# A SwiGLU block of a decoder kernel, run in two parts of 1024 tokens with its weights read twice

### Which function is being tuned?

```python
D_MODEL, BATCH, SEQ, D_FF = 1024, 8, 2048, 2816
...
        mixed = (ga * y_a + gb * y_b) @ w_o[l]
        x = x + gt1[:, None, :] * mixed

        # ---- channel-mixing sub-layer: dense SwiGLU ----
        h2 = _modulate(_rmsnorm(x, norm2_g[l]), sh2, sc2)
        gu = h2 @ w_gu[l]
        f_g, f_u = jnp.split(gu, 2, axis=-1)
        ffn = (jax.nn.silu(f_g) * f_u) @ w_down[l]
        x = x + gt2[:, None, :] * ffn

    return _rmsnorm(x, final_g)
```

### What does the change do?

The FFN runs chunks 0 and 1 first and then chunks 2 and 3: all 22 gate-up tiles of a part, then its 8 down units per chunk, each with 22 matmuls over all hidden tiles in one PSUM group. The weights of gate-up and down are therefore loaded once per part, through the same four slots; the last four down weights go into the space of the normed activations. The squares of the last norm are added up on VectorE, and one matmul with ones sums each chunk over the partitions. The norms of chunks 0 and 1 lie in the second part's gate-up stage. Chunk 3's down units, norm and stores run in two pieces of 256 tokens; its gain is multiplied in ahead of the sum on ScalarE, and the last piece's 8 scalings are shared by VectorE (5) and GpSimd (3) and stored in four transfers on two queues.

```diff
-FGROUPS = [(0, 4), (4, 10), (10, 16), (16, 22)]
+PIECES = {0: ((0, 512),), 1: ((0, 512),), 2: ((0, 512),), 3: ((0, 256), (256, 256))}
...
-O_AB, O_SG, O_OT = M + 16384, M + 81920, M + 16384
-O_N2, O_N2SQ = M + 94208, M + 86016
+O_AB, O_SG, O_OT, O_OT3 = M + 16384, M + 81920, M + 102400, O_H + 22528
+O_N2, O_N2SQ, O_SUMB = M + 94208, M + 86016, M + 61440
 O_H1, O_H2, O_CF = M + 61568, M + 109824, M + 102400
-NWR, NOT = 4, 8
+NWR, NOT = 4, 4
...
+    loads = [(k + sfx, i) for sfx in ("", "b") for (k, n0, n1) in (("w8", 11, 22), ("wd", 0, 8)) for i in range(n0, n1)]
+    place = {"n": 2}
+
+    def next_load():
+
+        n = place["n"]
+        if n < len(loads) - 4:
+            s.append(("load",) + loads[n] + ("CDAB"[n % 4],))
+        if n == len(loads) - 5:
+            s.extend([("load",) + loads[n + 1 + i] + ("H%d" % i,) for i in range(4)])
+        place["n"] += 1
...
+    def gu(j, r):
+        s.append(("gu", j, r))
+        if j % 2 == 1 and r % 2 == 1:
+            next_load()
...
     pipeline(wo, "sq2", "st2", "h2")
-    gu(0, 0, 0)
-    gu(0, 1, 0)
-    s.extend([("h2", 2, k) for k in range(KD)])
-    left, one = appliers("h2", 3)
-    for n, (j, r) in enumerate([(0, 1), (1, 1), (2, 0), (3, 0), (2, 1), (3, 1), (0, 2), (1, 2)]):
-        gu(0, j, r)
-        if n == 1:
-            s.append(("st2", 3))
-        elif n > 1:
-            one()
-            if n >= 6:
-                one()
-    while left:
-        one()
-
-    def gu_stage(g):
-        j0, j1 = FGROUPS[g]
-        if g == 0:
-            o = [(j, r) for r in range(NR) for j in (0, 1)] + [(j, r) for j in range(2, j1) for r in range(NR)]
-        else:
-            o = [(j, r) for j in range(j0, j1) for r in range(NR)]
-        for (j, r) in o:
-            if (j, r) not in gu_done:
-                gu(g, j, r)
-
-    def down_load(g):
-        for half in range(2):
-            s.append(("load", "wd", 2 * g + half, next_slot()))
-
-    def down(g):
-        down_load(g)
-        for m in range(KD):
-            for r in range(NR):
-                s.append(("dn", g, m, r))
-
-    gu_stage(0)
-    gu_stage(1)
+    rest = [("h2", 2, k) for k in range(KD)] + [("st2", 3)] + [("h2", 3, k) for k in range(KD)]
+    for j in range(22):
+        for r in (0, 1):
+            gu(j, r)
+            if rest:
+                s.append(rest.pop(0))
     while not gt["fin"]:
         gt_step()
-    down(0)
-    gu_stage(2)
-    down(1)
-    gu_stage(3)
-    down(2)
-    down_load(3)
-
-    def last(r, after):
+
+    def down(m, r, p=0):
+        s.extend([("dn", m, r, p), ("sqf", r, m, p)])
+
+    for m in range(KD):
+        down(m, 0)
+        down(m, 1)
+        next_load()
+    rest = [("out", 0, k, 0) for k in range(KD)] + [("out", 1, k, 0) for k in range(KD)]
+    for j in range(22):
+        for r in (2, 3):
+            gu(j, r)
+            if j == 0:
+                s.append(("stf", r - 2, 0))
+            elif rest:
+                s.append(rest.pop(0))
+    for m in range(KD):
+        down(m, 2)
+    rest = [("out", 2, k, 0) for k in range(KD)]
+    for p in (0, 1):
         for m in range(KD):
-            s.append(("dn", 3, m, r))
-            after()
-
-    pipeline(last, "sqf", "stf", "out")
-    s.extend([("out", 2, k) for k in range(KD)])
-    s.append(("stf", 3))
-    s.extend([("out", 3, k) for k in range(KD)])
+            down(m, 3, p)
+            if m == 1:
+                s.append(("stf", 3, 0) if p else ("stf", 2, 0))
+            elif m > 1 and rest:
+                s.append(rest.pop(0))
+                if rest:
+                    s.append(rest.pop(0))
+        s.extend(rest)
+        rest = [("out", 3, k, p) for k in range(KD)]
+    s.append(("stf", 3, 1))
+    s.extend(rest)
     return s
...
+_uses = [(("w8" + sfx, 11 + q), ("gv", 2 * q + 1, r)) for q in range(11) for sfx, r in (("", 1), ("b", 3))]
+LAST_USE = dict(_uses + [(("wd", m), ("dn", m, 1, 0)) for m in range(KD)])
+_fl = [t[1:] for t in ORDER if t[0] == "load" and (t[1], t[2]) not in LOAD_AFTER and t[1] in ("w8", "wd", "w8b", "wdb")]
+for _k, _i, _s in _fl:
+    if _s[0] == "H":
+        LOAD_AFTER[_k, _i] = [("gv", 21, 3)]
+    else:
+        _all = [t[1:] for t in ORDER if t[0] == "load" and t[3] == _s]
+        LOAD_AFTER[_k, _i] = [LAST_USE[_all[_all.index((_k, _i, _s)) - 1][:2]]]
 BG = [(h, n, q) for h in (0, 1) for n in range(16, 40) for q in (0, 1)]
 SC_SLOT = "EAB"
...
     outT3 = out_d.rearrange("(k p) t -> p k t", p=128)
+        slot.update({"H%d" % i: bfap(O_H + i * 5632, 2816) for i in range(4)})
...
-        abuf = [bfap(O_AB + g * 24576, 6 * S) for g in range(2)]
+        abuf = bfap(O_AB, 22 * 2 * TU)
+        sqx, total, totalb = ring32(O_N2SQ, 2), ring32(O_N2SQ + 4096, 2), [bfap(O_SUMB + i * 1024, TU) for i in range(2)]
+        otile3 = f32ap(O_OT3, 8 * 256)
         sg, otile = ring32(O_SG, 2), ring32(O_OT, NOT)
         bank = [ps[:, b * TU:(b + 1) * TU] for b in range(8)]
...
+        def ff(j, r):
+            return abuf[:, (j * 2 + r % 2) * TU:(j * 2 + r % 2 + 1) * TU]
...
+            def gu(j, r):
+                key = ("w8" if r < 2 else "w8b", 11 + j // 2)
+                s, blk = SLOT_OF[key], (j % 2) * 2
+                w.wait_ge(*at(*key))
                 wait_h(r, "h2")
                 group(next_bank(("gg", j, r)), w8(s, blk, r), ("gg", j, r))
                 group(next_bank(("gv", j, r)), w8(s, blk + 1, r), ("gv", j, r))
 
-            def down(g, m, r):
-                j0, j1 = FGROUPS[g]
-                i = 2 * g + m // 4
-                out = next_bank(("dn", g, m, r))
-                w.wait_ge(*at("wd", i))
-                for j in range(j0, j1):
+            def down(m, r, p):
+                c0, n = PIECES[r][p]
+                key = ("wd" if r < 2 else "wdb", m)
+                out = next_bank(("dn", m, r, p))
+                w.wait_ge(*at(*key))
+                for j in range(22):
                     w.wait_ge(*at("ff", j, r))
-                group(out, [(slot[SLOT_OF["wd", i]][:, kk * 512 + (m % 4) * 128: kk * 512 + (m % 4 + 1) * 128],
-                             tile(abuf[g % 2], kk, r)) for kk in range(j1 - j0)], ("dn", g, m, r))
+                group(out[:, 0:n], [(slot[SLOT_OF[key]][:, j * 128:(j + 1) * 128], ff(j, r)[:, c0:c0 + n]) for j in range(22)], ("dn", m, r, p))
+
+            def stat_f(r, p):
+                c0, n = PIECES[r][p]
+                out = take(6, ("stf", r, p))
+                w.wait_ge(*at("total", r, p))
+                group(out[:, 0:n], [(ones_d, totalb[r % 2][:, c0:c0 + n])], ("stf", r, p))
 
             for t in ORDER:
...
+            def square_f(r, k, p):
+
+                c0, n = PIECES[r][p]
+                cols = slice(c0, c0 + n)
+                w.wait_ge(*at("xdn", k, r, p))
+                if k > 0:
+                    i = n_sq["i"] % 2
+                    n_sq["i"] += 1
+                    if i in old_sq:
+                        w.wait_ge(*at("added", *old_sq[i]))
+                    else:
+                        w.wait_ge(*at("mm_st2", 3))
+                    old_sq[i] = (r, k, p)
+                    dst = sqx[i]
+                else:
+                    dst = total[r % 2]
+                    w.wait_ge(*at("mm_st2", 3))
+                    if r > 1:
+                        w.wait_ge(*at("total", r - 2, 0))
+                e.activation(out=dst[:, cols], in_=xk(k, r)[:, cols], func=AF.Square).then_inc(*sig_of("square_a", ("sqf", r, k, p)))
+                if r == 3:
+                    w.wait_ge(*at("sqf", r, k, p))
+                    e.activation(out=xk(k, r)[:, cols], in_=xk(k, r)[:, cols], func=AF.Identity, scale=vcol(C_GF + k)).then_inc(
+                        *sig_of("gained", ("xg", k, p)))
+
+            def rstd_f(r, p):
+                c0, n = PIECES[r][p]
+                to = rstdn[r % 2][:, c0:c0 + n]
+                w.wait_ge(*at("mm_stf", r, p))
+                if r > 1:
+                    w.wait_ge(*at("ot", r - 2, 7, 0))
+                else:
+                    w.wait_ge(*at("xn", r + 2, 7))
+                e.activation(out=to, in_=bank[6][:, 0:n], func=AF.Ln, bias=vcol(C_EPSR)).then_inc(
+                    *sig_of("rstd", ("lnvstf", r, p), ("freed", "stf", r, p)))
+                w.wait_ge(*at("lnvstf", r, p))
+                e.activation(out=to, in_=to, func=AF.Exp, scale=-0.5).then_inc(*sig_of("rstd", ("rsstf", r, p)))
+
+            def store_last(q):
+                for k in (2 * q, 2 * q + 1):
+                    w.wait_ge(*at("ot", 3, k, 1))
+                e.dma_start(out=outT3[:, 2 * q:2 * q + 2, 3 * TU + 256:4 * TU],
+                            in_=otile3[:, q * 512:(q + 1) * 512].rearrange("p (k t) -> p k t", k=2)).then_inc(*landed("d_last%d" % q, ("last", q)))
 
...
-            def gu(g, j, r):
+            def gu(j, r):
                 i = n_gu["i"] % 2
                 n_gu["i"] += 1
                 w.wait_ge(*at("mm_gv", j, r))
                 w.wait_ge(*at("sg", j, r))
```

(139 more changed lines are left out.)

5 lines of the change are left out of this document (removed), and 10 rows, old and new, of tables (LOAD_AFTER, SEMS).

### What does the profiler show before the change?

How to read it: one execution, slowest core, us unless ns; L and a number is a source line. 1 busy time by engine, 2 the same in 40 slices (tenths; PEclk the granted TensorE clock), 3 DMA queues, 4 the chain that set the end, 5 groups by cost and what they waited for, 6 DMA issues and landing times.

```text
span 965.4 us, 13393 instructions; the slowest of 8 cores (953.9 to 965.4 us)
## 1 busy us (share of the span) xinstructions
PE 894.6 (93%) x4416; PEld 398.9 (41%) x4416; DVE 490.8 (51%) x876; ACT 292.6 (30%) x437; POOL 38.3 (4%) x67
## 2 busy tenths in 40 slices
PE   1578989999899999999998999999999999999993
PEld 0133434444344344444443444444444444444441
DVE  2835735667765566755764232381114521135576
ACT  2444465646322322224662111101110011100252
POOL 0421010000000000000000000000000000000000
PEclk9589989999999999999999999999999999999997
DMA  8964466552456464262411433131122211110036
GB/s 268 289 172 131 90 134 119 109 117 53 110 161 200 150 194 115 83 128 64 81 29 41 102 77 66 17 71 33 33 44 44 43 33 33 34 33 1 1 121 228
DMA packets 39810, 92.98 MB, mean 96 GB/s; under 512 B 4416, under 2 KB 25152, under 8 KB 35392
## 3 DMA queue, kind: packets, MB, share of 16 engines
q1 hardware_dynamic: 34704, 60.57, 20.6%
q0 software_dynamic: 5040, 31.57, 18.4%
HBM read 106.78 MB, written 8.39 MB: 119 GB/s over the span
## 4 chain that ended last, share of the span: by engine, by line
PE 76%; DMA 11%; DVE 5%; issue 3%; ACT 3%; SPq 1%; POOL 1%; DVEq 0%; ACTq 0%; POOLq 0%
PE ps L475 74%; DMA arena<-wada 7%; PE ps L527 2%; DMA arena<-w 2%; DVE arena L874 1%; DMA arena<-xc 1%; SPq L1248 1%; DVE ps L992 1%; DMA arena<-cb 1%; DVE arena L943 0%; ACT arena L767 0%; POOL arena L1175 0%; DVE arena L1103 0%; DVE arena L947 0%; SPq L1240 0%
## 5 line engine op out<-in xcount | busy, mean ns | idle before, releaser
L475 PE MATMUL ps<-arena 128*128 128x512 bf16 x3840 | 848.3, 384 | 53.5 <-DVE arena L856 16.2
L475 PEld LDWEIGHTS ps<-arena 128*128 128x128 bf16 x3840 | 378.4, 99 | 521.9 <-issue 81.5
L1064 DVE TENSOR_TENSOR arena<-ps,arena 128x512 bf16<-128x512 f32 x88 | 60.7, 691 | 225.2 <-PE ps L475 210.8
L793 ACT ACTIVATE arena<-ps 128x512 f32<-128x512 f32 x88 | 52.2, 596 | 294.1 <-PE ps L475 294.0
L1090 DVE SCALAR_TENSOR_TENSOR arena<-ps,arena 128x512 f32<-128x512 f32 x128 | 96.0, 750 | 50.0 <-PE ps L475 46.6
L992 DVE SCALAR_TENSOR_TENSOR ps<-arena 128x256 f32<-128x256 f32 x96 | 41.5, 432 | 31.0 <-DMA arena<-wada 24.9
L767 ACT ACTIVATE arena<-arena 128x512 bf16<-128x512 f32 x64 | 35.6, 617 | 66.7 <-DVE arena L1090 49.4
L754 ACT ACTIVATE arena<-ps,arena 128x512 f32<-128x512 f32 x32 | 22.0, 687 | 66.8 <-PE ps L475 43.5
L759 ACT ACTIVATE arena<-ps,arena 128x512 f32<-128x512 f32 x32 | 22.0, 687 | 49.3 <-PE ps L475 46.5
L1033 DVE SCALAR_TENSOR_TENSOR arena<-ps,arena 128x512 f32<-128x512 f32 x32 | 24.0, 749 | 19.0 <-PE ps L475 18.8
L1170 POOL DMA_DIRECT2D arena<-w x22 | 11.7, 534 | 539.7 <-PE ps L475 470.4
(11 more groups left out here) (71 smaller groups left out, 347.8 us busy)
## 6 DMA issues: line engine op xcount, KB each, us to landing
arena<-w POOLq DMA_DIRECT2D x22, 1024.0 KB, 8.6
arena<-wada SPq DMA_DIRECT2D x96, 128.0 KB, 3.1
arena<-arena SPq DMA_DIRECT2D x64, 130.0 KB, 2.9
arena<-xc SPq DMA_DIRECT2D x8, 1024.0 KB, 9.8
arena<-wada SPq DMA_DIRECT2D x16, 512.0 KB, 16.7
arena<-xc SPq DMA_DIRECT2D x4, 2048.0 KB, 9.2
outT<-arena SPq DMA_DIRECT2D x32, 256.0 KB, 2.5
arena<-wd POOLq DMA_DIRECT2D x8, 768.0 KB, 7.4
```

Source lines behind the costliest of these rows:

```text
L475: mm = e.matmul(out, lhsT=lt, rhs=rh, start=(i == 0), stop=(i == n - 1))
L793: e.activation(out=sg[i], in_=psum("gg", j, r), func=AF.Silu).then_inc(*sig_of("silu_g", ("sg", j, r), ("freed", "gg", j, r)))
L1064: e.tensor_tensor(out=tile(abuf[g % 2], j - FGROUPS[g][0], r), in0=psum("gv", j, r), in1=sg[i], op=ALU.mult).then_inc(*sig_of("ff_out", (" ...
```

### How long did it take before?

| what | before |
|---|---|
| median of 3 runs | 966.18 us (965.33 to 967.29) |
| profiled execution, its own time | 966.97 us |
| its span on the slowest core (all: 953.9 to 965.4) | 965.4 us |
| TensorE matmul busy | 894.6 us (93%) |
| VectorE, ScalarE busy | 490.8 us, 292.6 us |
| bytes of the hardware DMA queue, of the software one | 60.57 MB, 31.57 MB |
| matmuls on the chain that ended last | 76% |

### Faster or slower?

New time over old: 0.9824, so faster.

| what | before | after |
|---|---|---|
| median (lowest to highest) | 966.73 us (965.33 to 967.80), 4 runs | 949.46 us (947.87 to 950.54), 4 runs |
| ratio, 95% interval | | 0.9824 (0.9809 to 0.9839) |
| profiled execution, its own time | 966.97 us | 949.00 us |
| its span on the slowest core (all) | 965.4 us (953.9 to 965.4) | 947.2 us (936.0 to 947.2) |
| bytes of the software DMA queue | 31.57 MB | 48.34 MB |

What follows compares the result with a forecast made beforehand. The prediction took TensorE to bound the kernel through the FFN. From 966.2 us it took 3.6 (wait), 4.5 (sums) and 12.6 (tail) and added 2 (narrow matmuls), giving 947.5 us, range 942 to 955.

Steps and rivals of the forecast that it cites:

- TensorE's wait for the normed tiles of chunk 3: In the FFN ahead of the tail: the 3.6 us wait goes, since chunk 3 is not needed until the second part.
- the smaller sums of the last norm, in TensorE's line: Chunks 0 to 2: of 24 sum matmuls three and a half remain, saving 20.5 x 0.22 = 4.5 us.
- the tail behind the last down matmul: From the last down matmul to the span's end: 21.1 us falls to 8.5, 12.6 us less.
- matmuls of 256 columns: On TensorE: 352 matmuls of 256 columns where 176 of 512 stood, set at an estimated 2 us of cost.
- TensorE sets the pace: Through the FFN TensorE bounds the kernel, matmuls without a gap at 0.22 us each; what leaves its line counts.
- The doubled weight reads are hidden: FFN weight loads: a load lands in 8.6 us with three units ahead, so the doubled loads should hide.
- the strongest way to a slower kernel: Second part's 19 loads each hold TensorE up 2 us: 38 us come back, time 985 us; slower had chance 0.04.
- the sum for the new tail: Behind the last down matmul, for 256 tokens: 7.3 us from update to store, plus 1.2 us of hand-overs, 8.5 us.

### Why was the prediction right?

The prediction was 947.5 us in a range of 942 to 955, with faster at 0.93. Measured were 949.46 us, 17.3 less than before. Its mechanism is the one that the runs show, but each of its four terms was off by 1.5 to 2.4 us, two came out better than forecast and two worse, so that the sum came out within 2 us in part by luck.

**The main cause.** Work was taken from behind the last down matmul and from TensorE's own line, and the two-part order kept VectorE's new work out of TensorE's way. On every core the stretch from the last update of the output projection to the end of the span fell, from 488.9 to 490.6 us (by core) to 471.3 us. Of that, 10 to 11 us came out of the tail behind the last down update (20.6 to 22.1 us before, 10.8 after), and about 7.9 us out of the stretch ahead of it.

The terms, on the slowest core of either kernel, split at the end of the last down matmul:

| term | forecast | measured |
|---|---|---|
| TensorE's wait for the normed tiles of chunk 3 | -3.6 us | -5.3 us |
| the smaller sums of the last norm, in TensorE's line | -4.5 us | -2.7 us |
| the tail behind the last down matmul | -12.6 us | -10.2 us |
| matmuls of 256 columns | +2 us | +0.5 us |
| together | -18.7 us | -17.7 us, where the stretch fell by 17.8 us |

**TensorE sets the pace, and a matmul taken out of its line is gained in full: right, but one part was counted twice.** When chunks 0 to 2 got eight sum matmuls again in the changed kernel, 21 more of 0.216 us, the stretch grew by 4.5 us on every core. The prediction put the same 4.5 us down for the change. But in the kernel before, the eight sums of chunk 2 stood behind the last down matmul (944.4 to 946.1 us on the slowest core), and so they were already inside the 21.1 us of the old tail. Only the 16 of chunks 0 and 1 stood ahead of it, where three and a half stand now: 12.5 x 0.216 = 2.7 us.

**The wait for the normed tiles of chunk 3 goes: right, but undersized.** The prediction counted its 3.6 us. On all cores of the kernel before the granted clock fell to 0.50 behind that wait, for 3.4 us on seven of them, which hold the work of 1.7 us. The change did away with these 1.7 us too.

**The matmuls of 256 columns cost little: right, put too high.** The prediction allowed 2 us for want of a row. The changed kernel's matmuls from 623 to 936 us (count, busy us, mean ns of one; the single durations overlap):

```profile
L473 PE MATMUL ps<-arena 128*128 128x512 bf16 x1273 | 275.1, 379 | 0.0
...
L473 PE MATMUL ps<-arena 128*128 128x256 bf16 x352 | 38.8, 273 | 0.0
```

That is 0.216 us for 512 columns and 0.110 us for 256, where half of 0.216 is 0.108. With chunk 3 in one piece TensorE's stretch was only 0.5 us shorter. The Trainium skill, "TensorE: Matmul & The Clock Gate", section "Back-to-back issue gap", gives N / 2.4 + 2.5 ns for a single matmul by itself, an estimate of 109 ns for 256 columns, and says that in a stream this is too high at 512 columns, 216 ns against 131. In this case's stream the trace shows 216 and 110 ns, which fits the formula and not the 131.

**The doubled weight reads are hidden: right.** That they make weights late was the strongest way to a slower kernel that the prediction named. No core waits for a weight in the FFN, and with only an eighth of each second load, 30 MB less read per core, the stretch stayed at 471.3 us.

**The tail shrinks by 12.6 us: right in kind, too large in size.** The step that was mis-sized is the sum for the new tail: 8.5 us forecast, 10.9 us measured. It priced five scalings on VectorE at 0.43 us each, 2.2 us, with GpSimd's three running beside them for nothing, and 2.5 us for the store behind them. The five took 3.35 us, since three of them took 0.94 us beside GpSimd, and the end came 4.1 us after the last; what stands ahead of the scalings took 0.4 us less than forecast. With all eight on VectorE each took 0.42 us, the eight took 2.77 us, the end came 2.8 us after the last, and the tail behind the last down update was 9.0 us instead of 10.8. So the share given to GpSimd made the tail longer by 1.8 us: 0.6 us by the scalings, and 1.0 us because GpSimd's closing row (DRAIN, the row with which each engine ends the program) ended 4.5 us after its last scaling and held the end of the program, when the last store had already landed. The other 0.2 us is not assigned. The Trainium skill, "SBUF — State Buffer", section "Who interferes with whom", says that a VectorE instruction with two SBUF inputs contends with a GpSimd instruction that reads SBUF; the trace agrees, 0.94 against 0.42 us.

**What the two pieces bring.** With chunk 3 in one piece of 512 tokens the stretch was 3.8 us longer: the tail 15.1 instead of 10.8 us, TensorE's part 0.5 us shorter. The larger share of the tail's gain, 5.5 to 7 us from 20.6 to 22.1 down to 15.1, is there without the pieces. It belongs to the one sum matmul, to the squares added up tile by tile, and to chunk 2's norm, which no longer stands ahead of chunk 3's. Before, chunk 3's eight squares alone took 4.25 us behind chunk 2's Ln and Exp, and its eight sums 3.57 us behind the squares, at a granted clock of 0.50:

```profile
947.57 4.25 ACT L767 ACTIVATE arena<-arena 128x512 bf16<-128x512 f32 x8
...
951.97 3.57 PE L475 MATMUL ps<-arena 128*128 128x512 bf16 x8 [5.87 <-ACT arena L767]
```

No run takes these apart one by one.

**What the prediction did not say: the gain needs an order with room for VectorE.** The same new end, put on the old order of four groups, made the kernel slower than before in both forms that were tried: 39 us longer on that stretch with each addition right behind its square, 10 to 14 us longer (500.4 to 503.2) with the additions two tiles behind. The tail became as short there as in the changed kernel (9.8 and 10.5 to 10.9 us); what was lost lies ahead of it. A down unit over six tiles lasts 1.3 us on TensorE, while VectorE owes each unit an update, an addition and a scaling of 0.75, 0.69 and 0.74 us; in the second attempt VectorE was busy for 17.9 and 18.2 us of 20 and TensorE waited. A down unit over all 22 tiles lasts 4.75 us and leaves that room. Reading the weights twice is the price of this order, and it cost nothing here.

**What stays open.** The two parts with the old norm were not run, so the order and the new norm are priced together, by the terms above. Nor was any other old-order form tried than these two.

### What carries over to other kernels?

When TensorE sets the pace, price a change by the matmuls that leave its line, by the waits it loses with the clock that falls behind them, and by what stands behind the last matmul, and see that no matmul is counted in two of these. Before work moves from TensorE to VectorE, compare VectorE's work for each unit with the unit's matmul time: longer accumulation groups make the room, and a second weight read is a cheap price when a load lands in less time than the matmuls that use one load take (here 8.8 us against four units of 3.5 us). Helping VectorE with GpSimd in a tail is to be measured first: most of VectorE's tiles took more than twice as long here while GpSimd multiplied beside it, and the program ended only when GpSimd had closed.

### What had not been expected of the hardware

- VectorE's multiplication of two SBUF tiles of 128x256 takes 0.42 us alone and 0.94 us while GpSimd multiplies too; for 128x512 tiles it took 1.75 us beside GpSimd. Five on VectorE and three on GpSimd took longer (3.35 us) than eight on VectorE (2.77 us).
- GpSimd's closing row ended 4.5 us after its last multiplication, on all eight cores of the changed kernel, and the end of the span followed it by 0.2 us.
- A single wait of 3.6 us in a stretch where TensorE is otherwise busy was followed on every core by 3.4 us or more at a granted clock of 0.50.
- Some 34 MB more read from HBM per core (140.33 against 106.78 MB), on eight cores at once, were hidden: with 30 MB of them left out the FFN's time did not change by 0.1 us.
